# A hybrid gMLP and linear-attention layer: opening order, constant part and norm of v moved

## The diff under test

v0 is loaded in two halves with x of tile 2 between them, and the products of v0 of tiles 0 and 1 are split into two halves of four chunks. The two spreads of b_s move behind the low-rank products of tiles 2 and 3. In ScalarE's order the low-rank copies come earlier, v of a tile is normed ahead of the SiLU of the gate of the tile before it, and x of tile 4 is squared later. The constant part moves from the bg stage to the av and au of tile 0; the transpose of bo comes one tile later. GpSimd masks w_s within the bg stage instead of before it. The small loads and w_s move to other queues or wait for weight blocks.

```diff
@@ -220,6 +218,7 @@
     ld_xr = [sem(f"ld_xr{i}") for i in range(NX)]
     st_out = [sem(f"st_out{i}") for i in range(NX)]
     ld_w = {k: sem("ld_w_" + k) for (k, c0, n) in WBLOCKS}
+    ld_v0_rest = sem("ld_w_v0_chunks_4_to_7")
     ld_wo = [sem(f"ld_wo{i}") for i in range(2)]
     ld_hT, ld_boT, ld_kd = sem("hT_transposed"), sem("boT_transposed"), sem("kd_transposed")
 
@@ -307,13 +306,18 @@
             sy.dma_start(out=out[t * 128:(t + 1) * 128, :], in_=xr[t % NX][:, :]).then_inc(st_out[t % NX], 16)
 
         load_xn(0)
-
-        sy.wait_ge(ld_w["k"], 16)
+        sy.dma_start(out=bsr, in_=b_s[:, :]).then_inc(ld_bs, 16)
+        sy.wait_ge(s_fill, FILL["wa2f"])
+        for g in range(4):
+            sy.dma_start(out=wa2f[32 * g:32 * g + 16, :], in_=w_a2[:, :]).then_inc(ld_wa2, 16)
+        sy.wait_ge(ld_w["bg0"], 16)
         sy.dma_start(out=bng[:, :], in_=bn_g[:, :]).then_inc(ld_bng, 16)
         sy.dma_start(out=lng[:, :], in_=ln_g[:, :]).then_inc(ld_lng, 16)
         sy.dma_start(out=lnb[:, :], in_=ln_b[:, :]).then_inc(ld_lnb, 16)
+        sy.wait_ge(ld_w["bg1"], 16)
         sy.dma_start(out=flat(wTf), in_=w_s[:, :]).then_inc(ld_wT, 16)
         sy.wait_ge(s_Q, 2)
+        sy.wait_ge(ld_w["ag1"], 16)
         load_xn(G)
         sy.wait_ge(ld_wo[1], 16)
         sy.dma_start(out=pgB[:, :], in_=post_g.partition_broadcast(128)).then_inc(ld_pgB, 16)
@@ -376,6 +380,17 @@
             for c in range(8):
                 ins = te.matmul(pt[:, :], lhsT=hT[:, c, :], rhs=wi[what][:, c, :], start=(c == 0), stop=(c == 7))
             ins.then_inc(done(what, t), 1)
+
+        def v0_chunks(t, chunks):
+
+            te.wait_ge(s_hT, t + 1)
+            if t == 0:
+                te.wait_ge(ld_v0_rest if chunks[0] else ld_w["v0"], 16)
+            pt = pb[place["v0", t][0]] if chunks[0] else claim("v0", t)
+            for c in chunks:
+                ins = te.matmul(pt[:, :], lhsT=hTs[t][:, c, :], rhs=wi["v0"][:, c, :], start=(c == 0), stop=(c == 7))
+            if chunks[-1] == 7:
+                ins.then_inc(done("v0", t), 1)
 
         def by_feature(what, t):
 
@@ -523,23 +538,25 @@
 
         te.wait_ge(s_ident, 1)
         transposed_h(0)
-        spread_b_s(0)
         low_rank(0)
-        spread_b_s(1)
         transposed_h(1)
+        v0_chunks(0, range(0, 4))
         te.wait_ge(s_wa2, 1)
         gate(0)
         low_rank(1)
-        by_token("v0", 0)
+        v0_chunks(1, range(0, 4))
+        transposed_h(2)
         gate(1)
-        by_token("v0", 1)
-        transposed_h(2)
+        v0_chunks(0, range(4, 8))
+        v0_chunks(1, range(4, 8))
+        low_rank(2)
+        spread_b_s(0)
         transposed_h(3)
-        low_rank(2)
-        by_token("v0", 2)
+        v0_chunks(2, range(0, 8))
         gate(2)
         low_rank(3)
-        by_token("v0", 3)
+        spread_b_s(1)
+        v0_chunks(3, range(0, 8))
         gate(3)
         for t in range(G):
             by_feature("q", t)
@@ -557,16 +574,17 @@
         by_token("v1", 3)
         for t in range(G):
             by_token("bg0", t)
+            if t > 1:
+                transposed_bo(t - 2)
             by_token("bg1", t)
-            if t in (1, 2):
-                constant_part(t - 1)
             attend(t)
-            if t > 0:
-                transposed_bo(t - 1)
         by_token("av0", 0)
+        transposed_bo(G - 2)
         by_token("av1", 0)
+        constant_part(0)
         by_feature("au0", 0)
         transposed_bo(G - 1)
+        constant_part(1)
         by_feature("au1", 0)
         for t in range(1, G):
             by_token("av0", t)
@@ -576,7 +594,7 @@
             spatial(t - 1)
             by_feature("ag0", t - 1)
             by_feature("ag1", t - 1)
-            if t == 1:
+            if t == 2:
                 transposed_h(G)
         low_rank(G)
         spatial(G - 1)
@@ -745,33 +763,29 @@
         se.dma_start(out=cst[:, :], in_=consts[:, :]).then_inc(ld_cst, 16)
         se.dma_start(out=gt[:, :], in_=pre_g[:, :]).then_inc(ld_gt, 16)
         se.dma_start(out=nba2[:, :], in_=b_a2[:, :]).then_inc(ld_ba2, 16)
-        se.dma_start(out=bsr, in_=b_s[:, :]).then_inc(ld_bs, 16)
-        se.wait_ge(s_fill, FILL["wa2f"])
-        for g in range(4):
-            se.dma_start(out=wa2f[32 * g:32 * g + 16, :], in_=w_a2[:, :]).then_inc(ld_wa2, 16)
         se.wait_ge(s_konst, 2)
         se.activation(out=stat[:, 39:40], in_=mhalf[:, 0:1], func=AF.Exp)
         square_x(0)
         square_x(1)
-        copy_b_s(0)
         copy_lr(0)
-        copy_b_s(1)
         se.wait_ge(s_nba2, 1)
+        square_x(2)
+        copy_lr(1)
         log_decay(0)
-        copy_lr(1)
-        square_x(2)
         square_x(3)
         log_decay(1)
         copy_v(0, 0)
+        copy_lr(2)
         copy_v(0, 1)
-        copy_lr(2)
+        copy_b_s(0)
+        copy_lr(3)
+        copy_b_s(1)
+        log_decay(2)
         decays_q(0)
+        copy_v(0, 2)
         decays_k(0)
-        copy_v(0, 2)
-        log_decay(2)
-        copy_lr(3)
+        log_decay(3)
         copy_v(0, 3)
-        log_decay(3)
         decays_q(1)
         decays_k(1)
         decays_q(2)
@@ -791,14 +805,16 @@
             silu_b(t)
             square_o(t)
         gelu_v(0)
-        square_x(G)
         gelu_u(0)
         norm_v(0)
         for t in range(1, G):
             gelu_v(t)
             gelu_u(t)
+            filled(se, "sp1", t - 1)
+            norm_v(t)
             silu_a(t - 1)
-            norm_v(t)
+            if t == 1:
+                square_x(G)
         copy_lr(G)
         silu_a(G - 1)
         log_decay(G)
@@ -996,21 +1012,21 @@
         ve.wait_ge(ld_ba2, 16)
         ve.tensor_scalar(out=nba2[:, :], in0=nba2[:, :], scalar1=-1.0, scalar2=None, op0=ALU.mult).then_inc(s_nba2, 1)
         take_hT(1)
+        mean_x(2)
+        scale_x(2)
         ve.wait_ge(s_fill, FILL["keep0"])
         sum_decays(0)
-        mean_x(2)
-        scale_x(2)
+        take_hT(2)
+        sum_decays(1)
         mean_x(3)
         scale_x(3)
-        take_hT(2)
         take_hT(3)
-        sum_decays(1)
         sum_decays(2)
         sum_decays(3)
         take_q(0)
         take_q(1)
+        take_k(0)
         take_q(2)
-        take_k(0)
         take_q(3)
         ve.wait_ge(s_fill, FILL["scT tiles"])
         for t in range(G):
@@ -1018,26 +1034,26 @@
                 take_k(t + 1)
             take_scores(t)
         ve.wait_ge(ld_bng, 16)
-        ve.wait_ge(ld_lnb, 16)
-        ve.wait_ge(s_Bs, 2)
         for t in range(G):
             update_state(t)
-            if t in (1, 2):
-                add_constant_part(t - 1)
             mean_o(t)
             if t > 0:
                 take_boT(t - 1)
             normed_o(t)
+        ve.wait_ge(ld_lnb, 16)
+        ve.wait_ge(s_Bs, 2)
+        add_constant_part(0)
         take_boT(G - 1)
+        add_constant_part(1)
         stats_v(0)
-        mean_x(G)
         ve.wait_ge(ld_lng, 16)
         for t in range(1, G):
-            if t == 1:
+            stats_v(t)
+            if t == 2:
+                mean_x(G)
+            gate_sum(t - 1, 0)
+            if t == 2:
                 scale_x(G)
-            stats_v(t)
-            gate_sum(t - 1, 0)
-            if t == 1:
                 take_hT(G)
         gate_sum(G - 1, 0)
         sum_decays(G)
@@ -1121,6 +1137,10 @@
                     ge.dma_start(out=wi[k][:, :, :].rearrange("p c n -> p (c n)"), in_=w_in[:, 8 * offset[k]:8 * (offset[k] + n)],
                                  max_dma_last_dim=8192).then_inc(ld_w[k], 16)
 
+        def load_v0(c0, landed):
+            a = 8 * offset["v0"] + 512 * c0
+            ge.dma_start(out=wi["v0"][:, c0:c0 + 4, :].rearrange("p c n -> p (c n)"), in_=w_in[:, a:a + 2048]).then_inc(landed, 16)
+
         def load_x(t):
             ge.dma_start(out=xn_[t], in_=x[t * 128:(t + 1) * 128, :]).then_inc(ld_x[t], 16)
 
@@ -1185,8 +1205,9 @@
         ge.memset(lns_t[:, :], LNS).then_inc(s_konst, 1)
         load_weights(("lr",))
         load_x(1)
-        load_weights(("v0",))
+        load_v0(0, ld_w["v0"])
         load_x(2)
+        load_v0(4, ld_v0_rest)
         load_x(3)
         load_weights(("q",))
         ge.wait_ge(s_konst, 2)
@@ -1201,27 +1222,31 @@
         load_weights(("bg1", "av0"))
         decay_differences(0)
         load_weights(("av1", "au0"))
+        ge.wait_ge(s_Bs, 2)
         decay_differences(1)
         load_weights(("au1", "ag0", "ag1"))
         decay_differences(2)
         decay_differences(3)
         ge.wait_ge(s_poolfill, 2)
-        ge.wait_ge(ld_wT, 16)
         tril = cst[:, K_TRIL:K_TRIL + 128].unsqueeze(1).to_broadcast([128, 8, 128])
-        ge.tensor_tensor(out=wTb[:, :, :], in0=wTf[:, :, :], in1=tril, op=ALU.mult)
-        ge.tensor_tensor(out=wTf[:, :, :], in0=wTf[:, :, :], in1=tril, op=ALU.mult).then_inc(s_wTf, 1)
         scaled_state(0)
         for t in range(G):
             if t + 1 < G:
                 scaled_state(t + 1)
             root_o(t)
```

(20 more changed lines are left out.)

## The program it belongs to

```python
def chunked_sgu(u, v, ln_g, ln_b, w_s, b_s):          # chunks of 128 positions, 8 groups of 128 channels
    vn = layernorm(v, ln_g, ln_b)
    w = tril(w_s)
    sp = einsum('gts,bnsgc->bntgc', w, vn) + b_s
    return u * sp

def hybrid_layer(x, ...):                             # x (8, 2048, 1024) float32
    h = rmsnorm(x, pre_g)
    a_u, a_v, a_gate, b_q, b_k, b_v, b_gate, b_lr = split(h @ w_in)      # w_in (1024, 6160)
    a_out = chunked_sgu(gelu(a_u), gelu(a_v), ...) * silu(a_gate)
    log_a = log_sigmoid(b_lr @ w_a2 + b_a2) / 16
    o = gla_chunked(b_q, b_k, b_v, log_a)             # S_t = diag(a_t) S_{t-1} + k_t v_t^T, o_t = q_t S_t
    b_out = rmsnorm(o per head, b_norm_g) * silu(b_gate)
    y = concat([a_out, b_out]) @ w_out
    return x + rmsnorm(y, post_g)
```

## Baseline

| | before |
|---|---|
| median of 3 runs | 543.16 us (543.02 to 543.48) |
| profiled execution | 544.03 us; span of the slowest core 543.0 us, cores 539.3 to 543.0 us |
| TensorE matmul busy | 511.0 us (94%) |
| VectorE, ScalarE, GpSimd busy | 282.0 us (52%), 292.2 us (54%), 257.8 us (47%) |
| chain that ended last | TensorE 88%, VectorE 3%, ScalarE 3%, issue 2%, GpSimd 2% |

### Its profile

One profiled execution on the slowest core, in us unless ns is written; L12 is line 12 of the kernel. 1 busy time (PEld: TensorE's weight loads), 2 busy tenths in 40 slices (PEclk: granted clock), 3 DMA queues, 4 the chain that ended last, 5 costly groups with the idle time before them and its releaser, 6 DMA issues.

```text
span 543.0 us, 13493 instructions; the slowest of 8 cores (539.3 to 543.0 us)
## 1 busy us (share of the span) xinstructions
PE 511.0 (94%) x5092; PEld 343.4 (63%) x5092; DVE 282.0 (52%) x578; ACT 292.2 (54%) x567; POOL 257.8 (47%) x268
## 2 busy tenths in 40 slices
PE   2879969998999999999999999999999999999995
PEld 1368535878545757676675857676674857676572
DVE  3645365534133436656474745646474745646453
ACT  2563534564531464656556564656556564756471
POOL 5490533254562453625455363635446363535441
PEclk9989998999999999999999999999999999999998
DMA  8999997982153222333323222333322223313001
GB/s 165 207 162 187 170 172 145 170 147 97 39 136 112 104 54 67 97 61 108 59 89 63 68 57 71 97 61 108 59 88 44 86 59 70 98 21 102 7 40 40
DMA packets 42081, 51.39 MB, mean 95 GB/s; under 512 B 31201, under 2 KB 31329, under 8 KB 42018
## 3 DMA queue, kind: packets, MB, share of 16 engines
q1 hardware_dynamic: 36416, 31.61, 21.5%
q0 software_dynamic: 4896, 18.38, 20.0%
q10 hardware_dynamic: 706, 0.54, 0.5%
HBM read 51.73 MB, written 8.39 MB: 111 GB/s over the span
## 4 chain that ended last, share of the span: by engine, by line
PE 88%; DVE 3%; ACT 3%; issue 2%; POOL 2%; ACTq 1%; DVEq 0%; POOLq 0%
PE pb L388 31%; PE pb L377 28%; PE po L489 19%; PE pb L434 2%; PE pb L464 1%; PE po L450 1%; PE po L453 1%; PE pb L423 1%; PE pb L521 1%; DVE t L973 1%; POOL edk L1140 1%; PE pb L501 1%; PE pb L409 1%; PE pb L505 1%; DVE St L905 1%
## 5 line engine op out<-in xcount | busy, mean ns | idle before, releaser
L377 PE MATMUL pb<-wi_bg,hT 128*128 128x512 bf16 x256 | 59.5, 387 | 4.3 <-DVE Qsb L963 4.3
L388 PE MATMUL pb<-hT,wi_ag 128*128 128x128 bf16 x1024 | 61.4, 222 | 0.0
L388 PEld LDWEIGHTS pb<-hT,wi_ag 128*128 128x128 bf16 x1024 | 59.9, 99 | 0.2
L388 PE MATMUL pb<-hT,wi_au 128*128 128x128 bf16 x1024 | 59.9, 219 | 0.0
L377 PE MATMUL pb<-wi_v,hT 128*128 128x512 bf16 x256 | 59.8, 385 | 0.0
L388 PEld LDWEIGHTS pb<-hT,wi_au 128*128 128x128 bf16 x1024 | 58.1, 98 | 1.2
L377 PE MATMUL pb<-wi_av,hT 128*128 128x512 bf16 x256 | 57.9, 379 | 0.0
L1177 POOL TENSOR_TENSOR xr<-xr,t 128x1024 f32<-128x1024 f32 x15 | 35.2, 2348 | 38.1 <-DVE t L973 38.1
L1140 POOL TENSOR_TENSOR edk<-cs 128x256 f32<-128x256 f32 (+1 forms) x44 | 41.1, 965 | 24.4 <-DVE cs L872 24.4
L1149 POOL TENSOR_SCALAR Sb<-St,EX 128x256 bf16<-128x256 f32 x64 | 29.8, 484 | 36.2 <-ACT EX L678 21.4
L1163 POOL TENSOR_TENSOR usg<-usg,t 128x1024 f32<-128x1024 f32 x13 | 30.7, 2361 | 33.2 <-DVE t L945 33.2
(11 more groups left out here) (191 smaller groups left out, 955.2 us busy)
## 6 DMA issues: line engine op xcount, KB each, us to landing
xr<-x SPq DMA_DIRECT2D x16, 512.0 KB, 4.4
out<-xr SPq DMA_DIRECT2D x15, 512.0 KB, 2.9
xn<-x SPq DMA_DIRECT2D x12, 512.0 KB, 5.3
wreg<-w_out POOLq DMA_DIRECT2D x2, 2048.0 KB, 21.6
wi_v<-w_in POOLq DMA_DIRECT2D x2, 1024.0 KB, 21.0
wi_bg<-w_in POOLq DMA_DIRECT2D x2, 1024.0 KB, 33.0
wi_av<-w_in POOLq DMA_DIRECT2D x2, 1024.0 KB, 36.8
wi_au<-w_in POOLq DMA_DIRECT2D x2, 1024.0 KB, 44.8
```

Of the source, the lines that this page charges most:

```text
L377: ins = te.matmul(pt[:, :], lhsT=hT[:, c, :], rhs=wi[what][:, c, :], start=(c == 0), stop=(c == 7))
L388: ins = te.matmul(pt[:, j * 128:(j + 1) * 128], lhsT=wi[what][:, c, j * 128:(j + 1) * 128], rhs=hT[:, c, :], start=(c == 0), stop=(c == 7))
```

## Timing with the edit

Change in run time: -0.63%.

The changed kernel takes 540.4 us (median of 4 runs, 539.0 to 540.5 us) against 543.5 us before in the same rounds: a ratio of 0.9937, interval 0.9921 to 0.9953. By this ratio it is about 3.4 us faster. Slow runs, in which some cores had a lower clock (558.4 us here, 616.8 and 624.9 us in two of the experiments, 599.4 us of the kernel before beside them), are left out of every time, range and ratio. The forecast was 533.9 us, 9.3 us less than before, in a range of 530.5 to 538.8 us.

A forecast was written before the change was run, and what follows sets the result against it. TensorE was taken to bound the kernel, held in its first 140 us by waits and a lowered clock. Gains of 4 + 2.8 + 3.5 = 10.3 us, less about 1, gave 533.9 us, range 530.5 to 538.8 us.

The forecast's parts named there:

- Opening, counted as 4 us faster: Up to q: low-rank copy ahead of the decays saves 3.4 us and about 1.7 of slow clock, less 1 to 2.
- its way to a slower kernel: Late w_s stalls GpSimd, decay sums hold x of tile 3, TensorE waits about 12 us: 546 us, slower given 0.05.
- bg stage, counted as 4.8 us less with 2 us coming back: State updates start over 19.5 us instead of 24.3; constant parts return behind the stage, about 1.0 us each; net 2.8.
- Norm of v, counted as 1.9 us and 1.6 of slow clock: Norming v ahead of the gate removes TensorE's wait for v of tile 3 and the slow clock behind: 3.5 us.
- One microsecond set aside for a late w_s: About 1 us deducted for new waits: w_s loaded only after bg1 landed, masked by GpSimd between two scaled states.
- The late moves: The gains counted behind the opening: 2.8 us net in the bg stage and 3.5 us from norming v earlier.

## Afterwards

### Why the prediction was wrong

It had the direction right, and missed the size by a factor of nearly three: 9.3 us forecast, about 3.4 us measured. The cause is the opening, the part up to the q products. With the opening of before put back and all else changed, the kernel took 538.4 us, 1.16% less than before; with the new opening alone it took 546.3 us, 0.29% more than before.

- **Opening, counted as 4 us faster: this step failed.** The prediction took one wait of TensorE off the list, 3.4 us for the low-rank copy of tile 3, with 1.7 us of slow clock behind it, and saw that x of tile 3 would stand behind the second decay sum, but let that delay only the later chain of decays. (That x of tile 3 could hold TensorE stood only in its way to a slower kernel, as a part of 12 us that were to begin with a late w_s.) The 3.4 us did go. But TensorE itself needs x of tile 3 for its next transpose, and needs the PSUM banks in which v0 stands until ScalarE has copied it. The new orders put x behind a decay sum, the copy of v0 of tile 0 behind a log decay, and the copy of v0 of tile 2 behind a log decay and a decay of q, this last one also behind a low-rank copy for which ScalarE idled 5.64 us on the slowest core. So waits of 1.3 to 1.5, 1.0 (0.5 on one core) and 1.8 us came in, the last on all cores but the slowest, and on six of the eight cores the clock fell to half between them. q started at 34.9 us on the median core instead of 33.6, and the bg stage behind it at 59.1 us instead of 58.2: 0.9 us later, not 4 earlier. With those three orders changed and the loads left as they were, q started at 31.4 us and bg at 56.1, half of the 4 us, and the kernel took 535.6 us (0.9840 of before), 8.7 us less than before. Either kind of order changed alone left the wait of the other, and q within 0.6 us of where it was.
- **The price of a wait was read from one core.** The 3.4 us stood on the slowest core and three others; on the other four cores of the profile before that wait was 1.5 to 2.0 us. The slow clock behind it was taken over from another stage; in the opening, q to bg took 24.0 us on four cores and 25.6 to 26.6 on four. So there was less to win than was counted. And the two spreads of b_s were moved to between the low ranks and q at no price: with the three orders changed they took TensorE 1.1 us each there. What that place costs in the end was not tested.
- **bg stage, counted as 4.8 us less with 2 us coming back: right for the core that was read, by luck on the median.** The four state updates took 19.4 us instead of 24.3, at 6.46 us each, against 19.5 forecast. From the first product of bg to the first of ag, the gate behind the av and au of tile 0, the median core gained 2.9 us, and 2.8 had been counted. This agreement comes of two things that the prediction did not have, and that nearly cancel. Five of the eight cores had lost the clock behind both waits of the old bg stage, which took them 31 to 34 us, against 24.4 now, while the core that was read had lost it once and took 29.5; so those five won more. And av of tile 0 now waits 1.77 us for a bank, and on seven cores the clock falls behind that wait, which gives 1.7 us back: av to ag took 18.6 to 18.9 us there. With the opening of before the same wait of 1.77 us was there, no core's clock fell, av to ag took 17.2 us, and the stretch from bg to ag gained 4.6 us. So a part of the loss lies here, some 50 us after the start of q. Whether the opening brings that fall is not shown: with the new opening and the norm of v put back it fell on five of eight cores, with the three orders changed on three.
- **Norm of v, counted as 1.9 us and 1.6 of slow clock: right in kind, too large.** With the norm put back the kernel took 543.0 us, 0.38% more than the whole change, about 2.1 us. The 1.9 us held on all cores; the clock fell behind that wait on three cores of the kernel before and on six with the norm put back.
- **One microsecond set aside for a late w_s: it was not needed.** GpSimd masked w_s at 77.89 us without waiting for the load.

```profile
77.89 2.35 POOL L1239 TENSOR_TENSOR wTb<-xn,cst 128x1024 bf16<-128x1024 f32 x1
```

That row is GpSimd's of the changed kernel, and it shows no wait for w_s. The new waits came from orders, not from loads.

The late moves together earned 6.3 us with the opening of before, which is what was counted for them (2.8 and 3.5) without that microsecond. That the sum fits is luck too: by the stages of the median core it is 4.6 us up to ag and 1.9 behind it.

The time is that of the slowest core, and in the opening the fall of the clock is what spreads the cores. Under the change the two cores on which eight products of v0 of tile 2 took 1.89 us started q at 33.3 and 33.6 us; the six on which they took 3.11 to 3.62 us started it at 34.3 to 37.0, though their waits were nearly the same. The core at 37.0 had a granted clock of 0.50, which is 1.2 GHz, from 26 to 38 us, and eight products took 3.62 us there and 1.89 at 2.4 GHz. The Trainium skill, in "TensorE: Matmul & The Clock Gate", Part 1 ("The HAM clock gate"), has TensorE's clock passed in full or at half by how busy the engine was; the trace agrees in that 0.50 came behind a stretch in which the engine had waited 1.47 and 1.02 us, and 1.00 stayed on a core of the three changed orders that had waited 0.26 us there. But two cores that had waited 1.3 to 1.5 and 1.02 us kept the full clock.

### What to carry to other kernels

When calls of one engine are put in another order, write down for each call that moves back which engine waits for its result next, and whether it holds a buffer that the critical engine must claim: taking out the longest wait of a list can let in others, and here three orders, that of x of tile 3 on VectorE and of two copies of v0 on ScalarE, hid about 5 us: 0.9840 of the time before instead of 0.9937. Test a bundle of moves part by part: the late part of this change was worth 6.3 us by itself, and the new opening took 2.9 us of it back. Read a wait on all cores before it is counted, and count the clock behind it as a chance, not as a price.

### What the runs showed that was not expected

The same wait of 1.77 us in front of av was followed by a half clock on seven of eight cores under the whole change and on none with the opening of before. A wait of 1.02 us ahead of the transpose of tile 3 was followed by eight products in 3.11 to 3.62 us on five cores of the changed kernel, and in 1.89 us on two. So in these runs the length of a wait alone does not tell whether the clock falls behind it. In the runs with the new opening the clock also fell behind later waits on more cores: behind the wait for the norm of v on all eight with the opening alone and on six with the norm put back, against three in the kernel before; these are single executions, and the cause stays open.
